# Hybrid decoder step on 8 cores: the scan and attention stage as one written order per engine, gates by Tanh, norm factors by token columns

## The chip, the cores and the metric

One Trainium2 chip, 8 cores, one launch. The prompt batch of 8 sequences and the 128 decode sequences are split evenly: each core handles one prompt sequence of 2048 tokens and 16 decode sequences of 4 tokens (64 tokens, called the samples). The cores exchange nothing. The metric is the device time of the slowest core, in microseconds.

## What is computed

One layer. `h = RMSNorm(x)`; one input projection of 1024 to 7696 columns gives u, v and gate (a spatial-gating MLP), z, xBC and dt (a Mamba-2 mixer), and q and mg (memory attention). The parts that the change touches:

```python
# Mamba-2 scan, 16 heads x 64, 2 groups, chunks of 128 tokens
y_diag = (C B^T * decay) (x dt);  y_off = C h_prev * exp(acum)
h      = h_prev * exp(acum_end) + B^T (x dt * to_end)       # chunk after chunk
y      = (y + d_skip * x) * silu(z)
yg     = y of one group of 512 columns
y      = yg * rsqrt(mean(yg * yg) + 1e-6) * ssm_norm_g       # gated RMSNorm, by group
# memory attention, 4 heads x 256, 256 memory tokens
k, v   = RMSNorm(mem) w_mem_k, RMSNorm(mem) w_mem_v
c_out  = (softmax(q k^T / 16) v) * silu(mg)
```

The three branch outputs, 3072 columns together, go through the output projection, the residual sum and a final RMSNorm. Outputs also are the final scan state, the memory keys and values, the conv tails and the layer-normed v of the samples.

## The kernel before, in words

The kernel is written engine by engine: TensorE (PE), VectorE (DVE), ScalarE (ACT), GpSimd (POOL) and SyncE (SP) each have a program, in order, with semaphores between them. Activations lie transposed in SBUF: `hn` holds h (1024 rows of features in 8 blocks, 2112 token columns), `mix` the 24 blocks of branch output. A projection piece is one block of 128 output features (c) by 512 tokens (q = 0 to 3; q = 4 is the 64 samples): 8 matmuls into one PSUM bank (`project`, the loop at L750), then one ACT or DVE instruction that takes it out of the bank. The weights pass through a ring of 5 slots of 512 KB (`BLOCKS`, each block two c), loaded by POOL (L585) when the block that held the slot is done.

Stages in the order of time: (1) norm, xBC projection with conv, z projection, to 214.9 us. (2) The third phase: scan steps n = 0 to 15 (group 0), among them the memory keys and values (mk, mv, L888), the turned keys (kT) and the q pieces of c = 0 to 3. (3) The fourth phase: scan steps 16 to 31 (group 1), among them the gates mg, q of c = 4 to 7, the attention of 4 heads by 4 token quarters, and the group norms. (4) The v pieces (L1019, Gelu on ACT), layer norm of v on DVE, the spatial weights' setup (`gmlp_setup`). (5) u and gate pieces, sample keys. (6) The output projection (L1137), sample scan and sample values, final norm.

A scan step n: PE `front` turns four blocks of x and one of B, and makes C B^T (L835 to L837), and spreads the decay exponents over 8 heads (L841) into the two banks RB = (5, 6); ACT copies the turned rows (L1944) and takes Exp (L1946, eR); PE `lift` adds the column terms to the same two banks (L853, L854); ACT takes Exp again (L1950, G); DVE copies C B^T (L1452), weighs x (L1456), multiplies G and eR (L1463, L1464); PE `state` makes B^T x (L860), DVE decays and adds the state (L1474, L1477), ACT narrows it to bf16 (L1956); PE `out` makes y (L871, L876) into bank 7, and DVE gates it by silu(z) (L1485). `front` of step n+1 is always issued in front of `state` and `out` of step n.

The order of phases 3 and 4 is made by `third_phase()` and `fourth_phase()`: items in a list, whole pieces, the same list read by PE, DVE and ACT, each taking its own part. A gate item is four projections in a row into banks 0 to 3 (`PROJ`); their four Silu then stand in one burst on ACT (`gated`, L1875), behind the next scan or exp item, in two buffers `mgb` of a head each. In phase 4 the attention scores use the two banks LOW = (0, 1); q pieces, turned shares, attention outputs and norms take the two banks HIGH = (2, 3). The attention of a (head, quarter): scores (L927), DVE row maximum (L1507), ACT four Exp with sums (L2000), DVE shares (L1513, L1516), PE turns them (L936), ACT copies (L2007), PE two output pieces (L944), DVE multiplies each by its gate (L1522). The group norm of 512 tokens: ACT squares 128x2048 (L2017), PE four matmuls with a 128x128 block of ones (L952), ACT Ln and Exp (L2022, L2024) for the factor of each token on all partitions, DVE four multiplies from SBUF (L1530).

POOL between these phases: weight blocks 5 to 21 in order, then a copy of the keys and values to another place (`moved`, L612, L613) behind y of step 15, then blocks 22 to 27. SP stores mk and mv, and loads the spatial weights (L486) when the attention, the last y and the norm of group 0 are done.

Of the kernel before, what the change touches and what calls it, by code (L numbers as in the profile page):

```python
# [85 lines left out]
def build(table):  # L86
# [84 lines left out]
    def bank_bf(b, n=1):  # L171
# [34 lines left out]
    mgb = [mix[:, 4096:8192].rearrange("p (c t) -> p c t", c=2),  # L206
           view(bc0, 4096, BF16).rearrange("p (c t) -> p c t", c=2)]
# [122 lines left out]
    def third_phase():  # L330

        units = [("mk", n, mt) for n in range(2) for mt in range(2)] + [("kT", 0, 0), ("kT", 1, 0)] + [("mv", n, mt) for n in range(2) for mt in range(2)]
        units += [("q", c, q) for c in range(4) for q in range(5)]

        seq, done = [], 0
        for n in range(16):
            seq += [("front", n)] + units[done:done + 1] + [("state", n)]
            upto = max(done + 1, len(units) * (n + 1) // 16)
            seq += units[done + 1:upto] + [("out", n)]
            done = upto  # L340
        return seq

    def fourth_phase():


        def gates(h, cc):
            return [("mg", 2 * h + cc, q) for q in range(4)] + [("gated", 2 * h + cc)]

        def queries(h, cc, *qs):
            return [("q", 2 * h + cc, q) for q in qs]  # L350

        def norm(g, q):

            return [("mean", g, q)] + ([("square", g, q + 1)] if q < 3 else [])

        def F(n):
            return [("front", n)]

        def S(n):
            return [("state", n)]  # L360

        def O(n):
            return [("out", n)]

        seq = F(16) + [("square", 0, 0)] + gates(0, 0) + S(16) + norm(0, 0) + O(16) + F(17) + norm(0, 1) + gates(0, 1) + S(17) + norm(0, 2) + O(17)
        free = [18, 21, 24, 28, 32]
        for h in range(4):
            steps = [x for n in range(free[h], free[h + 1]) for x in (F(n), S(n), O(n))]
            fill = {}
            if h == 0:  # L370
                seq += norm(0, 3)
            if h < 2:
                fill = {("scores", 0): queries(h + 2, 0, 0), ("exp", 0): queries(h + 2, 0, 1), ("scores", 1): queries(h + 2, 0, 2), ("exp", 1): gates(h + 1, 0), ("attend", 1): queries(h + 2, 0, 3),
                        ("scores", 2): queries(h + 2, 0, 4), ("exp", 2): queries(h + 2, 1, 0, 1), ("scores", 3): queries(h + 2, 1, 2), ("exp", 3): gates(h + 1, 1),
                        ("attend", 3): queries(h + 2, 1, 3, 4)}
            elif h == 2:
                fill = {("exp", 1): gates(3, 0), ("exp", 3): gates(3, 1)}
            else:
                fill = {("scores", 0): [("square", 1, 0)], ("exp", 1): norm(1, 0), ("exp", 2): norm(1, 1), ("attend", 2): [("mean", 1, 2)]}

            work = [[("scores", h, 0)], [("exp", h, 0)], [("scores", h, 1)]]
            for q in range(4):
                work += [[("turn", h, q)]] + ([[("exp", h, q + 1)]] if q < 3 else []) + [[("attend", h, q)]] + ([[("scores", h, q + 2)]] if q < 2 else [])
            done = 0
            for k, piece in enumerate(work):
                seq += piece
                upto = len(steps) * (k + 1) // len(work)
                for x in steps[done:upto]:
                    seq += x
                done = upto  # L390
                seq += fill.get((piece[0][0], piece[0][2]), [])
        seq, late = seq + [("square", 1, 3)], []

        order, rest, parts = [], [], 0
        for it in seq:
            if it[0] == "gated":
                assert not rest
                late = [it]
                rest, parts = [("mg", it[1], 4)], 0
                continue  # L400

            parts += it[0] in ("front", "state", "out")
            if parts == 3:
                order += rest
                rest = []
            if it[0] not in ("front", "state", "out", "square", "exp"):
                order += late
                late = []
# [1840 lines left out]
```

## Time and profile before

| | us |
|---|---|
| runs: median of 3 (lowest, highest) | 1059.97 (1055.5, 1139.79) |
| the profiled execution, its own time | 1051.9 |
| span of its slowest core (core 5) | 1050.4 |
| spans of the 8 cores | 1042.7 to 1050.4 |
| PE busy, share of the span | 901.5, 86% |
| DVE busy | 569.2, 54% |
| ACT busy | 564.4, 54% |
| POOL busy | 153.2, 15% |
| mean granted TensorE clock of core 5 | 0.947 |

Times of rows are from the start of core 5's span. Busy time is the time in which at least one instruction of the engine runs; overlapping instructions count once. The granted clock is 1.00 at 2.4 GHz and 0.50 at 1.2 GHz; between them is a mean over a stretch. A matmul's duration includes its way through the array, which the next one overlaps: what a group of matmuls costs is read from its start to the start of what follows it.

### The profile page before, as it was taken

The numbers are of one execution on the slowest core, as the hardware profiler recorded it, in microseconds if no ns is written. First come the engines' busy times: TensorE is split into PE (matmuls) and PEld (weight loads), VectorE is DVE, ScalarE is ACT, GpSimd is POOL, SyncE is SP. The second block draws the span as 40 slices with busy tenths as digits, with TensorE's granted clock in tenths as the row PEclk, the third lists the DMA queues.
The fourth block names the chain that finished last, engine by engine and source line by source line (L and its number), as shares of the span: only waits on it lengthen the run. The fifth ranks groups of instructions, "written<-read, shape, count | busy, mean of one in ns | idle before, by whom it ended". The sixth has DMA issues, their size and how long they took to land.

```text
span 1050.4 us, 18769 instructions; the slowest of 8 cores (1042.7 to 1050.4 us)
## 1 busy us (share of the span) xinstructions
PE 901.5 (86%) x6696; PEld 480.6 (46%) x6696; DVE 569.2 (54%) x968; ACT 564.4 (54%) x902; POOL 153.2 (15%) x184
## 2 busy tenths in 40 slices
PE   3679898978998578877776699999997999999987
PEld 2334445446554234444344344455554445545433
DVE  3688995436774355445558577354345343343242
ACT  3567776366676676757686533455566132323210
POOL 2200001001001000000000023311023033433310
PEclk9899999988998799998888899999999899999988
DMA  9952108219611010303010103695379859999941
GB/s 209 208 69 62 51 1 100 34 31 131 103 22 21 1 21 1 41 1 41 2 21 1 42 1 61 92 138 81 59 116 163 189 140 226 225 226 246 243 131 51
DMA packets 101575, 94.52 MB, mean 90 GB/s; under 512 B 6114, under 2 KB 83714, under 8 KB 101484
## 3 DMA queue, kind: packets, MB, share of 16 engines
q0 software_dynamic: 54832, 43.10, 31.3%
q1 hardware_dynamic: 46652, 50.22, 16.0%
q8 instruction: 56, 0.92, 0.4%
q14 instruction: 35, 0.29, 0.1%
HBM read 116.16 MB, written 20.24 MB: 130 GB/s over the span
## 4 chain that ended last, share of the span: by engine, by line
PE 62%; ACT 11%; DMA 9%; DVE 8%; issue 8%; SPq 1%; POOL 0%; DVEq 0%; ACTq 0%; POOLq 0%
PE pp L750 28%; PE pp L1137 12%; PE pp L1019 4%; DMA ring<-w_in 3%; ACT ar L2000 2%; DMA ar<-st_ssm 2%; DMA ar<-c_utri_s 2%; PE pp L888 1%; PE pp L1045 1%; PE pp L876 1%; DVE mix L1335 1%; DMA o_ssm_s<-ar 1%; PE pp L853 1%; PE pp L854 1%; PE pp L944 1%
## 5 line engine op out<-in xcount | busy, mean ns | idle before, releaser
L750 PE MATMUL pp<-hn,ring 128*128 128x512 bf16 (+1 forms) x1760 | 356.7, 355 | 22.0 <-DMA ring<-w_in 10.2
L750 PEld LDWEIGHTS pp<-hn,ring 128*128 128x128 bf16 x1760 | 151.7, 99 | 189.5 <-issue 39.7
L1335 DVE SCALAR_TENSOR_TENSOR mix<-pp,ar,mix 128x509 f32<-128x509 f32 (+1 forms) x144 | 97.8, 740 | 24.9 <-ACT mix L1819 24.5
L1137 PE MATMUL pp<-hn,mix 128*128 128x512 bf16 (+1 forms) x420 | 96.2, 381 | 0.0
L592 POOL TENSOR_TENSOR ar<-ar 128x1 f32<-128x1 f32 (+1 forms) x53 | 37.4, 706 | 369.2 <-DVE ar L1683 132.9
L1676 DVE TENSOR_TENSOR ar<-pp,ar 128x512 f32<-128x512 f32 (+1 forms) x34 | 23.2, 689 | 109.9 <-PE pp L1137 102.4
L1137 PE MATMUL pp<-ring,mix 128*128 128x512 bf16 (+1 forms) x300 | 73.4, 394 | 5.0 <-DVE mix L1785 3.6
L585 POOL DMA_DIRECT2D ring<-w_in x27 | 23.9, 888 | 310.8 <-PE pp L750 275.4
L1137 PEld LDWEIGHTS pp<-hn,mix 128*128 128x128 bf16 (+1 forms) x420 | 41.7, 99 | 49.9 <-issue 1.2
L1019 PE MATMUL pp<-ring,hn 128*128 128x512 bf16 (+1 forms) x272 | 59.9, 379 | 2.5 <-ACT mix L2022 2.5
L1819 ACT ACTIVATE mix<-pp,ar 128x509 f32<-128x509 f32 (+1 forms) x48 | 37.4, 778 | 43.1 <-PE pp L750 42.9
L1950 ACT ACTIVATE ar<-pp 128x1024 bf16<-128x1024 f32 x32 | 32.8, 1025 | 36.5 <-PE pp L854 36.2
L2101 ACT ACTIVATE hn<-ar 128x1024 bf16<-128x1024 f32 (+1 forms) x17 | 17.9, 1056 | 62.5 <-DVE ar L1676 62.4
L750 PE MATMUL pp<-hn,mix 128*128 128x512 bf16 (+1 forms) x224 | 46.4, 362 | 0.0
L1137 PEld LDWEIGHTS pp<-ring,mix 128*128 128x128 bf16 (+1 forms) x300 | 29.0, 102 | 37.0 <-issue 9.9
L1019 PEld LDWEIGHTS pp<-ring,hn 128*128 128x128 bf16 (+1 forms) x272 | 26.4, 98 | 35.1 <-issue 4.6
L2063 ACT ACTIVATE ar<-pp 128x512 f32<-128x512 f32 (+1 forms) x34 | 20.1, 598 | 39.6 <-PE pp L1019 38.4
L1623 DVE TENSOR_TENSOR ar<-ar 128x512 bf16<-128x512 bf16 (+1 forms) x40 | 15.0, 377 | 40.0 <-ACT ar L1885 38.9
L1863 ACT ACTIVATE mix<-pp 128x512 bf16<-128x512 f32 (+1 forms) x40 | 20.3, 524 | 30.3 <-PE pp L750 30.3
L1463 DVE TENSOR_TENSOR ar<-ar 128x1024 bf16<-128x1024 bf16 x32 | 22.1, 689 | 26.1 <-ACT ar L1950 26.1
L1686 DVE SCALAR_TENSOR_TENSOR ar<-ar 128x1024 f32<-128x1024 f32 (+1 forms) x17 | 27.9, 1640 | 13.8 <-POOL ar L592 13.8
L1530 DVE SCALAR_TENSOR_TENSOR mix<-mix,ar 128x512 bf16<-128x512 bf16 x32 | 21.9, 746 | 24.8 <-ACT ar L2024 20.8
(305 smaller groups left out, 1589.7 us busy)
## 6 DMA issues: line engine op xcount, KB each, us to landing
ring<-w_in POOLq DMA_DIRECT2D x27, 512.0 KB, 10.5
ar<-x_p SPq DMA_DIRECT2D x20, 512.0 KB, 8.5
ar<-ck POOLq DMA_DIRECT2D x16, 512.0 KB, 6.5
ar<-cv POOLq DMA_DIRECT2D x16, 512.0 KB, 9.9
y_p<-ar SPq DMA_DIRECT2D x16, 512.0 KB, 6.9
mix<-x_p SPq DMA_DIRECT2D x12, 512.0 KB, 7.9
ar<-st_ssm SPq DMA_DIRECT2D x22, 256.0 KB, 8.1
o_ssm_s<-ar SPq DMA_DIRECT2D x22, 256.0 KB, 7.5
```

What stands on the lines that cost most here:

```text
L585: e.dma_start(out=wview(kind, n), in_=w_src(kind, n).rearrange("(k p) c -> p k c", p=128)).then_inc(*W.mark(stage, kind, n))
L592: e.tensor_tensor(st[:L, col + 2:col + 3], st[:L, col + 1:col + 2], half_c[:L, :], ALU.pow).then_inc(*(G.mark("v", i) if stage == "v" else ...
L750: ins = e.matmul(bank(b)[:, 0:n], w[:, k, (c % 2) * 128:(c % 2) * 128 + 128], hnT[:, k, lo:lo + n], start=k == 0, stop=k == 7)
L1019: ins = e.matmul(bank(b)[:L], hnT[:, kk, i * 128:i * 128 + L], wpair("v", half, kk), start=kk == 0, stop=kk == 7)
L1137: ins = e.matmul(bank(b)[:L], mixT[:, k, i * 128:i * 128 + L], wout(k, half), start=k == 0, stop=k == 23)
L1335: e.scalar_tensor_tensor(to, row[:, 0:509 + kk] if q == 0 else row[:, kk:kk + 509], cwc[:, c, 1 + kk:2 + kk], to, ALU.mult, ALU.add).then_ ...
L1463: e.tensor_tensor(head3(Gd[n % 2]), head3(Gd[n % 2]), cbm[:, :].unsqueeze(1).to_broadcast([128, 8, 128]), ALU.mult).then_inc(*D.mark("ssd" ...
L1530: ins = e.scalar_tensor_tensor(y, y, cols[:, 4 * g + c:4 * g + c + 1], RS[g][:, 0:n], ALU.mult, ALU.mult)
L1676: e.tensor_tensor(x[:L, half * 512:(half + 1) * 512], bank(ps.of("out", i, half))[:L], x[:L, half * 512:(half + 1) * 512], ALU.add).then_i ...
L1686: e.scalar_tensor_tensor(x[:L, :], x[:L, :], st[:L, c + 2:c + 3], fgain[:L, :], ALU.mult, ALU.mult).then_inc(*D.mark("out", i, "scaled"))
L1819: e.activation(acc[u % 5][:, 0:given(q)[1]], bank(b)[:, 0:512] if q == 0 else bank(b)[:, 3:512], AF.Identity, bias=cwc[:, c, 0:1], scale=c ...
L1950: e.activation(Gd[n % 2][:, :], bank(ps.of("R", n), 2), AF.Exp).then_inc(*A.mark("ssd", n, "G"))
```

## The change

The lists of `third_phase()` and `fourth_phase()` go, and with them the rule that one list serves three engines. In their place stand four written orders, one for each of PE, ACT, DVE and POOL, of smaller pieces: `front` is split into turning (F) and exponent rows (R); the DVE products into two instructions (E, C) placed apart; state decay (d) and sum (h) apart; a projection into two halves of four matmuls (qa, qb, ga, gb); the two attention outputs (A) apart; the norm's multiplies in two pairs (N). Scan steps, memory, q, mg, attention, norms and the first four v tiles (8 half tiles) are woven in one order. The C B^T copy moves from DVE to ACT (K).

A gate is no longer Silu: ACT takes th = Tanh(mg / 2) into one of two fp32 buffers, and DVE takes (th + 1) * mg from the PSUM bank, which is twice silu(mg); the factor 0.5 is put on the values v (and on the sample output). There is one gate buffer of a head instead of two, and the bank is held until DVE has read it.

The group norm: PE sums the squares by 16 matmuls with one column of ones, so the sums stand by token in 4 columns (`token_squares`); DVE scales them (`group_means`), POOL raises them to the power -0.5 (`power`), and PE spreads them over 128 partitions by 4 fp32 matmuls with the identity (`spread`); DVE multiplies from that PSUM bank. Ln and Exp of ACT go.

Two weight blocks change places in the ring order (mg1 and q2, mg2 and q3). A ring slot is freed by the last half projection of its block in the written order. SP's loads of the spatial weights wait for the last gate and for the last sums.

```diff
-    mgb = [mix[:, 4096:8192].rearrange("p (c t) -> p c t", c=2),
-           view(bc0, 4096, BF16).rearrange("p (c t) -> p c t", c=2)]
+    mgb = mix[:, 4096:8192].rearrange("p (c t) -> p c t", c=2)
...
-    def third_phase():
...
-    def fourth_phase():
...
+    PE_SCAN = pieces("""
+        F.0 R.0 z.3 F.1 z.4 mka.0.0 mkb.0.0 mka.0.1 L.0 mkb.0.1 mka.1.0 R.1 mkb.1.0 Y.0 P.0 L.1 mka.1.1 P.1 mkb.1.1 R.2 Y.1 kT.0 L.2 F.2 kT.1 mva.0.0 mvb.0.0
...
+        qa.0.1 R.13 Y.12 P.13 qb.0.1 L.13 qa.0.0 F.14 qb.0.0 R.14 Y.13 F.15 qs.0.4 qa.0.2 L.14 qb.0.2 qa.0.3 R.15 qb.0.3 P.14 Y.14 L.15 F.16 mva.1.1 mvb.1.1
+        N.0.0 R.16 Y.15 B.0.0 ga.0.0 gb.0.0 ga.0.1 gb.0.1 N.0.1 ga.0.3 gb.0.3 qa.5.2 qb.5.2 qa.5.0 qb.5.0 S.0.1 qs.5.4 B.0.1 qa.5.1 qb.5.1 L.16 P.16 S.0.0
...
+        v.0 A.3.1.0 v.1 v.2 A.3.1.1 T.3.2 v.3 A.3.2.0 A.3.2.1 v.4 T.3.3 N.1.2 v.5 A.3.3.0 A.3.3.1 v.6 B.1.2 N.1.3 v.7 B.1.3
+        """)
+
+    ACT_SCAN = pieces("""
+        H.0 X.0 K.0 z.3 X.1 z.4 E.0 mk.0.0 G.0 mk.0.1 E.1 K.1 mk.1.0 G.1 H.1 E.2 mk.1.1 kT.0 H.2 X.2 G.2 K.2 kT.1 mv.0.0 E.3 H.3 mv.0.1 X.3 G.3 K.3 E.4 H.4
...
+    DVE_SCAN = pieces("""
+        d.0 D.0 D.1 mk.0.0 E.0 mk.0.1 C.0 mk.1.0 E.1 h.0 Z.0 C.1 d.1 mk.1.1 h.1 Z.1 E.2 d.2 D.2 mv.0.0 C.2 h.2 mv.0.1 E.3 Z.2 d.3 D.3 C.3 h.3 E.4 Z.3 d.4 D.4
...
+    POOL_SCAN = pieces("""
+        w.11 w.12 w.13 w.14 w.15 w.16 w.17 w.18 w.19 pow.0.0 moved w.20 pow.0.1 w.21 pow.0.2 w.22 w.23 pow.0.3 w.24 w.25 w.26 pow.1.0 pow.1.1 pow.1.2 pow.1.3
+        """)
...
+        def power(g, q):
+            po.wait_ge(*D.at("ynorm", g, q, "ms"))
+            po.wait_ge(*(P.at("ynorm", g, q - 1, "spread") if q > 0 else P.at("ynorm", g - 1, 3, "spread")))
+            e.tensor_tensor(st[:, 64:68], st[:, 60:64], half_c[:, :].to_broadcast([128, 4]), ALU.pow).then_inc(*G.mark("ynorm", g, q))
...
+        def half_projection(kind, c, q, half):
+
+            lo, n = cols_of(q)
+            if half == 0:
+                pe.wait_ge(*loaded(kind, c // 2))
+                take(free[0], (kind, c, q), (A, ("proj", kind, c, q)) if kind == "q" else (D, ("gates", c, q)))
+            w, b = wview(kind, c // 2), ps.of(kind, c, q)
+            for k in range(4 * half, 4 * half + 4):
+                ins = e.matmul(bank(b)[:, 0:n], w[:, k, (c % 2) * 128:(c % 2) * 128 + 128], hnT[:, k, lo:lo + n], start=k == 0, stop=k == 7)
...
         def scores(h, q):
+            free[0] = HIGH
...
+        def token_squares(g, q):
...
+            for i in range(4):
+                for c in range(4):
+                    ins = e.matmul(bank(b)[:, i:i + 1], SQ[:, c * 512 + i * 128:c * 512 + (i + 1) * 128], ones_b[:, 0:1], start=c == 0, stop=c == 3)
...
+        def spread(g, q):
...
+            for i in range(4):
+                ins = e.matmul(bank(b)[:, i * 128:(i + 1) * 128], st[:, 64 + i:65 + i].to_broadcast([128, 128]), ident_f[:, :], start=True, stop=True)
...
+        def memory_gate(c, q):
...
+            e.scalar_tensor_tensor(dst, th[k % 2][:, 0:n], 1.0, bank(ps.of("mg", c, q))[:, 0:n], ALU.add, ALU.mult).then_inc(*D.mark("gates", c, q))
...
-                e.activation(dst, src, AF.Silu).then_inc(*A.mark("proj", kind, c, q))
+                k = MG_PIECES.index((c, q))
+                ac.wait_ge(*P.at("ssd", 15, "front"))
+                ac.wait_ge(*D.at("ssd", 15, "cTe"))
+                if k >= 2:
+                    ac.wait_ge(*D.at("gates", *MG_PIECES[k - 2]))
+                e.activation(th[k % 2][:, 0:n], src, AF.Tanh, scale=0.5).then_inc(*A.mark("gates", c, q))
...
-            e.activation(RS[g], bank(ps.of("ms", g, q)), AF.Ln, bias=eps_c[:, :], scale=1.0 / 512).then_inc(*A.mark("ynorm", g, q, "ln"))
-            after()
-            e.activation(RS[g], RS[g], AF.Exp, scale=-0.5).then_inc(*A.mark("ynorm", g, q, "rstd"))
```

Letters of the orders: F, R, L, P, Y on PE are front, exponent rows, lift, state, out; X, K, E, G, H on ACT are the copies of turned rows and of C B^T, the two Exp, and the narrowed state; D, E, C, d, h, Z on DVE are weighing, the two products, decay, sum and gating; S, T, A are scores, turn, attention output; M, W, O the DVE parts of attention; N and B on PE are `token_squares` and `spread`; f and v the final state and a v half tile; w a weight block.

## Rows read from the trace of the kernel before

**Rows 1.** The page, part 2: 40 slices of 26.3 us, PE busy tenths and granted clock.
```profile
PE   3679898978998578877776699999997999999987
...
PEclk9899999988998799998888899999999899999988
```

**Rows 2.** Windows: stretch, length, busy us of PE, PEld, DVE, ACT, POOL (count), clock, DMA.
```profile
214.90:612.30 397.40, 315.50 (x2488) 178.47 (x2486) 226.69 (x360) 270.39 (x440) 21.84 (x22) 0.91 0.22 32
260.00:310.00 50.00, 48.09 (x482) 28.89 (x481) 36.70 (x64) 34.80 (x51) 2.62 (x3) 1.00 0.49 70
...
612.30:671.70 59.40, 57.67 (x295) 26.54 (x294) 42.54 (x82) 19.10 (x32) 18.71 (x19) 1.00 0.22 38
```

**Rows 3.** Timeline of PE, 275 to 282 us: start, duration of the group, line, shape, count.
```profile
275.23 1.89 PE L750 MATMUL pp<-hn,ring 128*128 128x512 bf16 x8
276.96 0.38 PE L860 MATMUL pp<-ar 128*128 128x512 bf16 x1
...
278.05 0.39 PE L750 MATMUL pp<-hn,ring 128*128 128x64 bf16 x8
278.28 0.39 PE L871 MATMUL pp<-mix,ar 128*128 128x128 bf16 x4
...
279.17 0.40 PE L835 MATMUL pp<-ar,mix 128*128 128x128 bf16 x4
...
279.52 0.61 PE L841 MATMUL pp<-ar 96*128 96x128 bf16 x8
279.97 1.89 PE L750 MATMUL pp<-hn,ring 128*128 128x512 bf16 x8
```

**Rows 4.** Groups of PE by form, 260 to 310 us: busy, mean ns, idle before.
```profile
L750 PE MATMUL pp<-hn,ring 128*128 128x512 bf16 x96 | 22.7, 379 | 0.0
...
L860 PE MATMUL pp<-ar 128*128 128x512 bf16 x9 | 3.4, 377 | 0.7 <-DVE ar L1452 0.7
```

**Rows 5.** Groups by form, 214.9 to 594 us.
```profile
L1875 ACT ACT_TABLE_LOAD x16 | 20.5, 1283 | 1.4 <-PE pp L750 1.1
...
L1530 DVE SCALAR_TENSOR_TENSOR mix<-mix,ar 128x512 bf16<-128x512 bf16 x28 | 19.2, 746 | 24.0 <-ACT ar L2024 20.8 <-ACT mix L2024 3.2
...
L944 PE MATMUL pp<-ar,mix 128*128 128x512 bf16 x64 | 18.5, 405 | 11.3 <-ACT ar L2007 5.7 <-ACT mix L2022 2.5 <-ACT mix L1863 2.3
...
L1452 DVE CAST ar<-pp 128x128 bf16<-128x128 f32 x32 | 9.1, 285 | 28.3 <-ACT ar L1944 28.2
...
L2022 ACT ACTIVATE ar<-pp,ar 128x512 f32<-128x512 f32 x4 | 2.7, 687 | 2.2 <-PE pp L952 2.2
...
L1854 ACT ACT_TABLE_LOAD x1 | 1.3, 1283 | 0.0
```

**Rows 6.** Timeline of ACT, 345 to 349 us.
```profile
344.92 0.69 ACT L1944 COPY ar<-pp 128x640 bf16<-128x640 bf16 x1
345.62 1.28 ACT L1946 ACT_TABLE_LOAD   x1
346.92 1.02 ACT L1946 ACTIVATE ar<-pp 128x1024 bf16<-128x1024 f32 x1
347.84 0.68 ACT L2022 ACTIVATE ar<-pp,ar 128x512 f32<-128x512 f32 x1
```

**Rows 7.** Timeline of PE: small and fp32 matmuls elsewhere in the program.
```profile
101.99 0.35 PE L734 MATMUL pp<-ar,hn 128*128 128x16 bf16 x8
...
172.64 0.67 PE L789 MATMUL pp<-ar,mix 128*128 128x256 f32 x2 [2.69 <-DVE ar L1399]
...
592.74 0.63 PE L985 MATMUL pp<-ar 128*128 128x128 f32 x4 [0.89 <-DVE ar L1477]
```

**Rows 8.** The page, part 6: issues of weight blocks, KB each, us to landing.
```profile
ring<-w_in POOLq DMA_DIRECT2D x27, 512.0 KB, 10.5
```

**Rows 9.** Timeline of DVE in the v stage: two layer norms in a row.
```profile
605.41 1.29 DVE L1279 BATCH_NORM_STATS2 ar<-ar 128x6 f32<-128x512 f32 x2
...
608.14 1.29 DVE L1279 BATCH_NORM_STATS2 ar<-ar 128x6 f32<-128x512 f32 x2
```

More of the change, by code:

```diff
@@ L328, in width @@
         return 64 if i == 16 else 128
-    def third_phase():
[L332 to L341, printed above, removed]
@@ L343, in fourth_phase @@
-    def fourth_phase():
[L346 to L408, printed above, removed]
-            order.append(it)
-            if it[0] in ("state", "front", "square", "exp"):
-                order += late
-                late = []
-        return order
@@ L986, in tensor_program, with v_half @@
             ins.then_inc(*P.mark("ssd", "final", g))
+        def v_half(k, banks):
+            i, half = V_TILES[k // 2], k % 2
+            L = width(i)
+            b = take(banks, ("v", i, half), (A, ("v", i, half)))
+            pe.wait_ge(*loaded("v", 2 * half))
+            pe.wait_ge(*loaded("v", 2 * half + 1))
+            for kk in range(8):
+                ins = e.matmul(bank(b)[:L], hnT[:, kk, i * 128:i * 128 + L], wpair("v", half, kk), start=kk == 0, stop=kk == 7)
+            ins.then_inc(*P.mark("v", i, half))
+        for name, *at in PE_SCAN:
+            if name == "F":
+                front(*at)
+            elif name == "R":
+                exponent_rows(*at)
+            elif name == "L":
+                lift(*at)
+            elif name == "P":
+                state(*at)
+            elif name == "Y":
+                out(*at)
+            elif name[:2] in ("mk", "mv"):
+                memory_rows(name[:2], *at, "ab".index(name[2]))
+            elif name == "kT":
+                keys_to_columns(*at)
+            elif name == "z":
+                project("z", 7, *at, banks=PROJ)
+            elif name in ("qa", "qb"):
+                half_projection("q", *at, "ab".index(name[1]))
+            elif name in ("ga", "gb"):
+                half_projection("mg", *at, "ab".index(name[1]))
+            elif name in ("qs", "gs"):
+                for half in range(2):
+                    half_projection("q" if name == "qs" else "mg", *at, half)
+            elif name == "S":
+                scores(*at)
+            elif name == "T":
+                turn(*at)
+            elif name == "A":
+                attend(*at)
+            elif name == "N":
+                token_squares(*at)
+            elif name == "B":
+                spread(*at)
+            elif name == "f":
+                last_state(*at)
+            elif name == "v":
+                v_half(*at, V4)
         def gmlp_setup(part):
@@ L2067, in sample_keys @@
+        for k in range(V_EARLY, 34):
+            v_half(k)
         def sample_keys(s):
```

484 lines of the change are left out of this document (245 added, 239 removed).

## The prediction

> **What bounds the kernel now.** I read the page's slices first, then windows by stage, then PE's timeline in a dense and in a thin stretch, then the groups by form, and ACT's timeline last. The slices [rows 1] show PE at 9 or more in most of the program, but at 6 to 8 in slices 15 to 23, with a granted clock of 0.8 to 0.9 there: that is the scan and attention stage. By windows [rows 2] the stretch from 214.9 us (the first scan step) to 612.3 us (the eighth v half tile done) takes 397.4 us; PE is busy 315.5 of them at a clock of 0.91, DVE 226.7, ACT 270.4. No engine is full: the stage is bound by engines waiting for each other in turn, and by matmuls that then run part of the time at the lower of the two clock levels. The v stage behind it has PE at 57.7 of 59.4 [rows 2]; what comes after 671.7 us is not touched.
>
> What is PE's own work in those 397.4 us? Prices from start to start at full clock [rows 3]: a projection piece of 8 matmuls of 512 columns 276.96 - 275.23 = 1.73 us; state and lift 278.05 - 276.96 = 1.09; eight of 64 columns 0.23; out 279.17 - 278.28 = 0.89; front 0.35; exponent rows 0.45. So a scan step costs 2.78. Eight matmuls of 256 columns are half a piece, 0.87; an attention output of two of 512 is 0.43; eight turns of 128 columns cost what the exponent rows do, 0.45.
>
> Sum of the new order: 32 steps x 2.78 = 89.0; 64 pieces of q and mg x 1.73 = 110.7; 16 sample pieces x 0.23 = 3.7; two z pieces 2.0; mk and mv 8 x 1.73 = 13.8; turned keys 0.9; scores 16 x 0.87 = 13.9; turns 16 x 0.45 = 7.2; outputs 32 x 0.43 = 13.8; norms 10.6 (below); final state 1; 8 v halves 13.8. Together 280 us. The old order's sum is the same with 8 x 4 x 0.216 = 6.9 for the norms: 277, so PE worked at 277 / 397 = 0.70 of its full pace. 117 us of the stage are idle PE or slow clock. That is what a better order can win, no more.
>
> **The change part by part.** *Norm on PE.* Out go four matmuls of 512 columns per (group, quarter); in come 16 of one column and 4 fp32 ones of 128. No row shows either. Sums: eight of 16 columns last 0.35 us in all [rows 7], so 16 cost at most 0.7 and, as those overlap, 0.42. Spread: four fp32 turns of 128 last 0.63; one fp32 matmul of 256 columns lasts 0.67, so four of 128 up to 1.34 [rows 7]. I take 0.9. Per norm 1.3, eight 10.6 against 6.9: +4 us, bounds 0 to +9.
>
> *ACT.* Out: 35 table loads of 1.283 us between 214.9 and 594 us, in six groups, from 16 at the old gates to a single one [rows 5] = 44.9; eight Ln and Exp at 0.69 and about 0.63 [rows 5] = 10.5. In: 32 C B^T copies at about the 0.285 that DVE took [rows 5] = 9; Tanh to fp32 costs what Ln to fp32 does, 0.69, some 0.09 more than a Silu, 3 us. 270.4 - 44.9 - 10.5 + 9 + 3 = 227: 0.81 of 280.
>
> *DVE.* Out: the C B^T copies, 9.1 [rows 5]; about four layer norms at 608.14 - 605.41 = 2.73 [rows 9], 11, which now stand behind the stage. In: 32 gate products from PSUM at 0.75 (as L1530, [rows 5]) and 8 of the samples at some 0.3, 26; the means, 2. 226.7 - 9.1 - 11 + 26 + 2 = 235: 0.84 of 280. The norm's multiplies read the factor from PSUM instead of SBUF; I keep 0.75 each.
>
> So PE is the longest of three, and none has much room. How near to 280 will it come? The old order has one stretch of fine mixing, 260 to 310 us: 12 pieces and 9 steps [rows 4], 12 x 1.73 + 9 x 2.78 and 16 matmuls of mv and some sample pieces (2.4) = 48.2 of 50 us, with ACT busy 0.70 and DVE 0.73 of it, at clock 1.00 [rows 2]. The new order asks ACT and DVE for these same shares when it runs at 0.87 of PE's pace. I therefore take 0.93 for its first 101 us of work (to the first scores, four free banks): 108 us.
>
> From there q, mg, turns, outputs and norms share two banks for 157 us of PE work, then 23 us of tail use others. Holding times without any waiting for turn: 29 gates x (1.73 + 0.69 + 0.75) = 92; 14 q x 2.42 = 34; 32 outputs x 1.18 = 38; 16 turns x about 1.55 (PE 0.45, and ACT's copy of 1024 columns at 1.1, from 0.69 for 640, [rows 6]) = 25; 6 sums x 0.6 and 7 spreads x 3.9 (PE 0.9, four multiplies 3.0) = 31; 12 sample pieces x 0.5 = 6. That is 226, or 113 per bank, in 116 takings. Each us by which a bank is freed late, on the mean, adds 58 us; up to 0.76 us late costs nothing. I take 1.2 us: 113 + 70 = 183, near 0.86 of PE's pace; the old order showed some 11 us of PE idle over 32 outputs in such banks [rows 5]. Tail 23 / 0.93 = 25. Stage: 108 + 183 + 25 = 316, with 2 us for what follows: 318.
>
> *POOL and weights.* w.18 and w.19 wait for the last mv halves; q2 is wanted N, R, Y, B, three pieces and N later, 0.42 + 0.45 + 0.89 + 0.9 + 5.2 + 0.42 = 8.3 us, and a block takes 10.5 us to land [rows 8] after an issue of about 0.9: 3 us of wait, 2 of them the term just named since B will wait as well. Behind w.19 on POOL stands the first power, so B.0.0 hangs on these issues too; w.20 stands behind the copy of keys and values, and has 18 us of PE work as cover.
>
> *Added waits.* Tanh k waits for the DVE gate k - 2; behind it on ACT stand the Exp of the scan, for which lift and out wait on PE. The mg bank waits for ACT and then DVE, the q bank for ACT alone. Both are in the 1.2 us. SP's loads of the spatial weights start at the last sums, a piece and a spread ahead of the end, so `gmlp_setup` may stop PE for some us; but DVE then has 17 layer norms (46 us) and the setup before it, more than PE's 45 us of v halves, and the u pieces wait for that: +3 us, bounds 0 to +6.
>
> **The sum.** 1050.4 - 397.4 + 318 + 3 = 974.0 us of span; the profiled execution's own time lies 1.5 above its span: 975.5. The median of the runs, 1059.97, is 8.1 above that execution: 983.6. I forecast 984.
>
> **Rivals.** *A, the gain stays in the two banks.* If banks are freed 2.2 to 2.9 us late on the mean, the middle stretch takes 241 to 281 us and the time is 1040 to 1080: no change that can be told. For it: the two banks carry gates that two engines must read in turn, and the spread holds one for 3.9 us. Against it: ACT and DVE at 0.8 of their time make such a mean queue only if the order is badly matched to the real durations; the durations of these rows are steady.
>
> *B, the table loads stay, and it gets slower.* If Tanh needs a table other than the one that holds Exp, ACT's order changes between Tanh and Exp 48 times: 48 x 1.283 = 62 us, ACT 289 us and the longest engine. At the share at which ACT was busy before, 270.4 / 397.4 = 0.68, the stage takes 425 us: 653 (the span without the stage, 1050.4 - 397.4) + 425 + 3 + 9.6 (1.5 and 8.1, as above) = 1091, slower. It decides from a share under 0.73. For it: no row has a Tanh, and Silu and Exp did swap tables each time. Against it: one load serves more than one function where it can; the load at 345.62 us is followed by Exp at 346.92 and by Ln at 347.84 with none between [rows 6], so loads are chosen with a view to what comes. The Trainium skill bears on its chance: "ScalarE: Activation LUTs", section "Table sets: the hidden batching unit", puts tanh and exp in one set, and "ScalarE activation tables: per-element evaluation and per-set limits", section "Table sets in the compiler and the runtime", has loads placed by the longest run that one set serves; the first is shown by no run here, the second agrees with [rows 6]. The first page, "What ACT_TABLE_LOAD costs", also charges a drain, some 2.66 us for each switch. The trace shows none: the load starts 0.01 us after the copy that began at 344.92 ends, and Exp starts 1.30 us after the load [rows 6]. By the page's figure rival B would cost 128 us of ACT, and the loads now there 93 instead of 45; I go by the row.
>
> *C, better than forecast.* At 0.95 of PE's pace throughout, the stage takes 295 us and the time is 653 + 295 + 9.6 = 958.
>
> **How the numbers follow.** The forecast's case (stage 293 to 373 with its tail) has 0.80, A 0.10, B 0.06, C beyond its end 0.04. The range 955 to 1036 holds 0.80. Faster by over 2% (about what a measurement of this kernel can tell from no change) means under 1039: 0.84; within 2% 0.09; slower 0.07.
>
> **What would show it.** Right: some 2 or 3 table loads instead of 35 between the first scan step and the first Gelu; that stretch to the eighth v half some 318 us, with a granted clock over 0.95; ACT busy near 227 and DVE near 235 in it; PE's remaining idle ended mostly by instructions that free banks 2 and 3; unchanged spans before 214.9 and after the last layer norm. Wrong: PE idle at weight blocks or at `spread` in long pieces; many table loads; a clock still at 0.9; or a v stage that grows by more than 6 us.

## The result, and the profile after

The changed kernel takes 981.04 us (median of 4 runs, 979.02 to 1103.26) beside 1057.74 of the kernel before on the same chip (a median of 4, one run more than in its table above): a ratio of 0.9285, 95% interval 0.9262 to 0.9308. The profiled execution took 980.76 us, with a span of 979.1 us on its slowest core, core 6. One run, the 1103.26, fell in a slower state in which the cores of one die show a lower clock (0.80 to 0.82 for 0.97); medians in us count such runs, ratios are formed without them.

The page of the changed kernel, part 2, answers to [rows 1] (40 slices of 24.5 us):

```profile
PE   2688889898899999999996999999997999999886
...
PEclk9899999999999999999997999999998999999999
```

The thin stretch of slices 15 to 23 is gone. What is left there is one dent, slice 22 (514 to 539 us), where the granted clock falls as well. The windows of core 6, with the columns of [rows 2]: from the first scan step to the first scores, the whole stage to the end of the eighth v half, its part from the first scores on, and from there to the first u taken out by ACT.

```profile
218.90:331.10 112.20, 102.20 (x1023) 66.36 (x1037) 74.70 (x115) 81.78 (x128) 15.96 (x15) 0.98 0.47 68
218.90:522.50 303.60, 282.95 (x2585) 174.18 (x2623) 228.09 (x355) 218.56 (x418) 25.76 (x26) 0.99 0.26 36
331.10:522.50 191.40, 180.75 (x1563) 107.82 (x1586) 153.39 (x240) 136.78 (x290) 9.80 (x11) 1.00 0.13 18
522.50:594.00 71.50, 61.92 (x289) 29.15 (x290) 53.41 (x103) 16.61 (x28) 22.05 (x23) 0.90 0.26 48
```

The same last stretch before the change (core 5), its eighth v half ending with PE at 610.5 us, 1.8 us ahead of the 612.3 that the prediction used:

```profile
610.50:668.10 57.60, 57.60 (x282) 26.89 (x281) 43.56 (x84) 16.14 (x27) 18.38 (x19) 1.00 0.17 33
```

The account of the two spans follows from these rows. The first scan step starts 4.0 us later (218.9 for 214.9), the stage takes 303.6 for 395.6 (610.5 - 214.9), so 92.0 less; the v stage 71.5 for 57.6, 13.9 more; the rest 979.1 - 594.0 = 385.1 for 1050.4 - 668.1 = 382.3, 2.8 more. The sum is -71.3, the difference of the spans. The slowest core is another one in each kernel, which matters for the two small terms: by medians over the 8 cores the start moves by 0.8 us only, and the last stretch gets shorter by 3.9 (table below). Either way the scan stage gave more than was forecast, and the v stage took a part of it back.

Groups by form in the stage, 218.9 to 522.5 us, of the changed kernel (they answer to [rows 5] and the prices of [rows 3] and [rows 7]):

```profile
L1526 DVE SCALAR_TENSOR_TENSOR mix<-ar,pp 128x512 bf16<-128x512 f32 x32 | 21.8, 684 | 9.7 <-ACT ar L1906 9.4 <-issue 0.2
...
L1906 ACT ACTIVATE ar<-pp 128x512 f32<-128x512 f32 x32 | 19.2, 600 | 22.6 <-PE pp L910 21.0 <-DVE mix L1526 1.4
L1558 DVE SCALAR_TENSOR_TENSOR mix<-mix,ar,pp 128x512 bf16<-128x512 bf16 x27 | 18.9, 741 | 2.4 <-PE pp L955 2.4
...
L1981 ACT CAST ar<-pp 128x128 bf16<-128x128 f32 x32 | 8.9, 277 | 1.4 <-DVE ar L1477 1.4
...
L1986 ACT ACT_TABLE_LOAD x1 | 1.3, 1283 | 0.0
L2056 ACT ACT_TABLE_LOAD x1 | 1.3, 1283 | 0.0
```

Two table loads are left in the stage, one for the first Exp and one for the first Gelu. In between Exp, Tanh, Square and Copy ran some 281 us under one load, from 224.9 to 506.2 us. That agrees with the Trainium skill, "ScalarE: Activation LUTs", section "Table sets: the hidden batching unit", which has tanh and exp in one set.

The waits of PE from the first scores to the eighth v half, the five longest (us in total, times, longest):

```profile
PE pp L910 <- DVE mix L1545: 2.0, 4, 0.5
PE pp L910 <- DVE mix L1526: 1.5, 3, 0.7
PE pp L947 <- DVE mix L1526: 1.2, 1, 1.2
PE pp L852 <- ACT ar L1986: 1.2, 2, 0.8
PE pp L938 <- DVE mix L1558: 0.6, 1, 0.6
```

Four of the five are takings of banks 2 and 3 that an attention multiply (L1545), a gate product (L1526) or a norm multiply (L1558) on DVE had not yet freed. They are short: PE idles 10.7 of 191.4 us.

PE's timeline behind the last norm shows where the v stage lost its time:

```profile
519.44 1.05 PE L955 MATMUL pp<-ar 128*128 128x128 f32 x8
520.33 0.54 PE L947 MATMUL pp<-ar 128*128 128x1 bf16 x16
520.73 1.89 PE L974 MATMUL pp<-ring,hn 128*128 128x512 bf16 x8
523.64 1.13 PE L955 MATMUL pp<-ar 128*128 128x128 f32 x8 [1.02 <-DVE mix L1558]
529.42 1.08 PE L1022 MATMUL pp<-ar 128*128 128x128 f32 x4 [4.65 <-DMA ar<-gm_bs]
534.36 1.09 PE L1022 MATMUL pp<-ar 128*128 128x128 f32 x4 [3.86 <-ACT ar L2056]
...
535.24 9.08 PE L974 MATMUL pp<-ring,hn 128*128 128x512 bf16 x32
...
547.06 7.08 PE L974 MATMUL pp<-ring,hn 128*128 128x512 bf16 x32
```

and the same place before, where the eighth v half, the setup and the ninth v half stand without a gap:

```profile
610.52 1.04 PE L994 MATMUL pp<-ar 128*128 128x128 f32 x8
611.39 7.07 PE L1019 MATMUL pp<-ring,hn 128*128 128x512 bf16 x32
```

From the end of the eighth half (520.73 + 1.73 = 522.46) to the start of the ninth PE now takes 12.8 us, before 0.9; and the first four halves behind that take 9.08 us instead of 7.07, as the clock has fallen (0.78 granted from 535.24 to 544.25 us). 11.9 + 2.0 = 13.9: the whole loss. ACT's timeline tells what the second wait of PE waited for:

```profile
517.73 0.60 ACT L2056 ACTIVATE ar<-pp 128x512 f32<-128x512 f32 x1
533.62 1.09 ACT L2056 ACTIVATE ar<-pp 128x512 f32<-128x512 f32 x2 [15.29 <-DMA o_ssm_p<-ar]
```

The Gelu of the seventh v half goes into the buffer in which the final state waits to be stored. The two stores stand on SP behind six loads for the spatial weights, and these now wait for the sums of the last norm. What of the 13.9 us hangs on this order is tried below.

### The profile page after: what moved, and what is told of

Same layout as the page of the kernel before. It is cut to its first block, busy times and chain, and to the rows that moved or that the text cites. A ratio compares the mean times of both kernels' runs of the same rounds, so it can differ in the third digit from the quotient of the medians.

```text
span 979.1 us, 19186 instructions; the slowest of 8 cores (965.3 to 979.1 us)
## 1 busy us (share of the span) xinstructions
PE 872.1 (89%) x6748; PEld 480.3 (49%) x6856; DVE 578.4 (59%) x984; ACT 513.2 (52%) x882; POOL 161.3 (16%) x192
## 4 chain that ended last, share of the span: by engine, by line
PE 65%; DMA 14%; DVE 8%; issue 7%; ACT 4%; SPq 1%; POOL 0%; DVEq 0%; ACTq 0%; POOLq 0%
PE pp L745 19%; PE pp L910 11%; PE pp L1158 10%; PE pp L974 5%; DMA o_ssm_s<-ar 4%; DMA ring<-w_in 4%; PE pp L1149 2%; DMA o_ssm_s<-mix 2%; DMA o_mk<-mix 2%; PE pp L876 2%; PE pp L1066 1%; DVE mix L1356 1%; PE pp L922 1%; PE pp L852 1%; PE pp L938 1%
## 5 line engine op out<-in xcount | busy, mean ns | idle before, releaser
L745 PE MATMUL pp<-hn,ring 128*128 128x512 bf16 (+1 forms) x1085 | 226.1, 358 | 17.1 <-DMA ring<-w_in 10.8
L910 PE MATMUL pp<-hn,ring 128*128 128x512 bf16 (+1 forms) x621 | 122.0, 340 | 6.7 <-DVE mix L1545 2.0
L974 PE MATMUL pp<-ring,hn 128*128 128x512 bf16 (+1 forms) x272 | 62.6, 388 | 0.0
L745 PE MATMUL pp<-hn,mix 128*128 128x512 bf16 (+1 forms) x220 | 45.3, 356 | 0.4 <-issue 0.2
L1492 DVE TENSOR_TENSOR ar<-ar 128x512 f32<-128x512 f32 x32 | 21.9, 687 | 27.1 <-ACT ar L1997 26.9
L721 PE MATMUL pp<-ar,mix 128*128 128x128 bf16 (+1 forms) x152 | 13.4, 241 | 26.6 <-DVE mix L1349 11.9
L1991 ACT ACTIVATE ar<-pp 128x1024 bf16<-128x1024 f32 x32 | 33.0, 1032 | 7.6 <-PE pp L853 7.3
```

Source lines behind the costliest of these rows:

```text
L745: ins = e.matmul(bank(b)[:, 0:n], w[:, k, (c % 2) * 128:(c % 2) * 128 + 128], hnT[:, k, lo:lo + n], start=k == 0, stop=k == 7)
L910: ins = e.matmul(bank(b)[:, 0:n], w[:, k, (c % 2) * 128:(c % 2) * 128 + 128], hnT[:, k, lo:lo + n], start=k == 0, stop=k == 7)
L974: ins = e.matmul(bank(b)[:L], hnT[:, kk, i * 128:i * 128 + L], wpair("v", half, kk), start=kk == 0, stop=kk == 7)
L1492: e.tensor_tensor(head3(hs), head3(hs), dec[:, i, g * 8:g * 8 + 8].unsqueeze(2).to_broadcast([128, 8, 64]), ALU.mult).then_inc(*D.mark("ss ...
L1991: e.activation(Gd[n % 2][:, :], bank(ps.of("R", n), 2), AF.Exp).then_inc(*A.mark("ssd", n, "G"))
```

## The experiments

Stages are read as medians over the 8 cores of each profiled execution, since the start of the first scan step moves by some 10 us from core to core (210.4 to 221.0 us in the changed kernel). "Scan": first to last turning of x. "Scores": first turning to first scores. "v to u": first v matmul to the first u taken out by ACT. "Stage": first turning to that u. "End": from there to the end of the core's span.

```
                            scan   scores  v to u  stage   end
before                      350.5  151.6   74.3    447.5   384.8
changed                     270.1  112.0   89.3    373.8   380.9
changed, second profile     270.4  112.3   88.3    373.6   380.1
stores first                269.9  111.8   86.5    370.6   379.7
Silu in the new order       314.9  112.3   88.7    419.1   381.3
Tanh in the old order       339.1  151.9   73.9    435.9   382.5
two banks early             275.8  117.7   89.1    378.9   381.2
PE longer                   284.3  118.4   89.3    388.9   380.7
DVE longer                  280.0  116.7   89.2    383.9   380.3
ACT longer                  277.1  117.8   88.6    379.7   380.7
stores first, setup late    269.9  111.9   85.0    369.2   384.0
and layer norms early       269.9  111.9   84.6    369.0   380.5
and free banks              270.3  112.2   79.7    364.3   387.8
```

The second profile of the changed kernel shows how far such medians repeat: 0.2 us for the stage, 1.0 for "v to u".

**Which part carries the gain: the Silu put back.** The changed kernel with

```diff
-                e.activation(th[k % 2][:, 0:n], src, AF.Tanh, scale=0.5).then_inc(*A.mark("gates", c, q))
+                e.activation(th[k % 2][:, 0:n], src, AF.Silu).then_inc(*A.mark("gates", c, q))
...
-            e.scalar_tensor_tensor(dst, th[k % 2][:, 0:n], 1.0, bank(ps.of("mg", c, q))[:, 0:n], ALU.add, ALU.mult).then_inc(*D.mark("gates", c, q))
+            e.scalar_tensor_tensor(dst, th[k % 2][:, 0:n], 0.0, th[k % 2][:, 0:n], ALU.add, ALU.add).then_inc(*D.mark("gates", c, q))
```

> The new order, but ACT takes Silu of the gate instead of Tanh, and DVE doubles it, at the same place and of the same shape. Some 48 table loads of 1.283 us come back on ACT, 62 us in the scan stage. Theory (the order carries the gain; ACT has about 80 us of room in 304): most of it is taken up by idle time of ACT, the stage grows by 10 to 30 us, time 991 to 1011. Rival (the loads carry the gain): the stage grows by 50 us or more, time over 1031.

It took 1029.09 us, 0.9678 of before (0.9615 to 0.9742); the stage is 45.3 us longer than with Tanh, all of it behind the first scores, where most gates are. The theory missed and the rival was nearly met. Its groups, 200 to 620 us, show the loads:

```profile
L1906 ACT ACT_TABLE_LOAD x24 | 30.8, 1283 | 12.3 <-PE pp L910 11.8
L1986 ACT ACT_TABLE_LOAD x9 | 11.5, 1283 | 0.2
L1991 ACT ACT_TABLE_LOAD x9 | 11.5, 1283 | 0.9 <-PE pp L853 0.8
L2023 ACT ACT_TABLE_LOAD x7 | 9.0, 1283 | 1.0 <-DVE ar L1531 0.9
```

Beside the load for Gelu, which both have, these are 49 where the changed kernel has one: 48 x 1.283 = 61.6 us more of ACT, and 45 of them reach the end of the stage. The window of its slowest core from the first scan step to the end of the eighth v half has ACT busy 280 of 348.6 us:

```profile
229.80:578.40 348.60, 300.62 (x2622) 175.75 (x2619) 230.01 (x355) 280.07 (x466) 25.69 (x26) 0.97 0.22 32
```

ACT's timeline around one of the loads:

```profile
404.89 0.60 ACT L1906 ACTIVATE ar<-pp 128x512 f32<-128x512 f32 x1
405.50 1.28 ACT L2023 ACT_TABLE_LOAD   x1
406.80 0.47 ACT L2023 ACTIVATE ar<-pp,ar 128x256 bf16<-128x256 f32 x1
```

A change of table costs 406.80 - 405.49 = 1.31 us here. The Trainium skill ("ScalarE: Activation LUTs", section "What ACT_TABLE_LOAD costs") adds a drain and comes to 2.66 us; these rows show none, and the measurement decides.

**The Tanh alone.** The kernel before, with Tanh and a DVE product in place of Silu, in the old order (the factor 0.5 put on the values, and the bank held until DVE has read it, as in the change):

```diff
-                e.activation(dst, src, AF.Silu).then_inc(*A.mark("proj", kind, c, q))
+                e.activation(dst, src, AF.Tanh, scale=0.5).then_inc(*A.mark("proj", kind, c, q))
...
+            e.scalar_tensor_tensor(dst, dst, 1.0, bank(ps.of("mg", c, q))[:, 0:n], ALU.add, ALU.mult).then_inc(*D.mark("gates", c, q))
```

> The kernel before, with the gates by Tanh on ACT and one multiply on DVE in the place of the burst of Silu, nothing else (the tanh is rounded to bf16 ahead of the multiply). The loads between Exp and Silu go, those between Exp or Tanh and Ln stay: some 10 to 16 instead of 35. Theory (the order carries the gain): at most the 25 us of loads that went come off, and 9 us of them are paid back as the banks are held for DVE: time 1035 to 1055. Rival (the loads carry the gain): time under 1010.

1050.0 us, 0.9835 of before (0.9781 to 0.989), as the theory has it; that it is faster at all is clear, that it is faster by 2% is not. 13 table loads are left between 200 and 620 us, where the kernel before has 38 (the largest two of its groups):

```profile
L2036 ACT ACT_TABLE_LOAD x5 | 6.4, 1283 | 3.8 <-PE pp L952 3.7
L1889 ACT ACT_TABLE_LOAD x3 | 3.8, 1283 | 0.1
```

25 loads fewer are 32 us of ACT, but the stage is only 11.6 us shorter. So the four corners of the stage are 447.5 (neither), 435.9 (Tanh alone), 419.1 (order alone) and 373.8 (both): alone the parts give 11.6 and 28.4, 40.0 together; as a pair they give 73.7. The missing 33.7 us is neither's own. The old order bunches the gates, which bounds the number of table changes (38 loads); the new order spreads them, which raises that number when they are Silu (50 in the same window), and it pays in full only when a change of function costs no load. "Order" stands here for all of the change but the function: the pieces and their order, the norm by token columns without Ln, and the copy of C B^T on ACT. These were not tried apart, so their shares in the 28.4 and the 33.7 us are not shown.

**Which engine sets the pace.** Three kernels, each with about 20 us more work on one engine and the same result: the state matmul four times, DVE's weighing twice, ACT's narrowing of the state twice.

```diff
+            for again in range(3):
+                e.matmul(bank(b), xsbm[n % 2][:, 512:640], xdtE[n % 2][:, :], start=True, stop=True)
```

> After, with the state matmul of each scan step issued four times instead of once (the result is the same): 32 x 3 more matmuls of 512 columns, at 0.216 us each 20.7 us more work for PE, none for the others. Read by the time from the first turning of x to the first u evacuation on ACT, 373.8 us in the changed kernel (median of its cores). Theory, PE is the engine whose length sets the stage: it grows by 18 to 23 us. Rival, the engines wait for each other in turn and PE's idle time takes the work up: under 10 us.

> After, with DVE's weighing of x done twice in each scan step (the result is the same): 32 x about 0.7 us, 22 to 25 us more work for DVE, none for the others. Read by the same stretch, 373.8 us. Theory, PE sets the stage and DVE (0.75 busy) has room: it grows by 4 to 10 us. Rival, DVE's place in the chain of turns counts as much as PE's: 15 us or more.

> After, with ACT's narrowing of the state done twice in each scan step (the result is the same): 32 x about 0.62 us, 20 to 23 us more work for ACT, none for the others. Read by the same stretch, 373.8 us. Theory, PE sets the stage and ACT (0.72 busy) has room: it grows by 3 to 8 us. Rival, ACT's place in the chain of turns counts as much as PE's: 14 us or more.

The times were 990.1, 988.26 and 982.66 us (0.9393, 0.9356 and 0.9321 of before; intervals 0.9349 to 0.9437, 0.9311 to 0.9401, 0.928 to 0.9363). The added groups, by form, one kernel each:

```profile
L860 PE MATMUL pp<-ar 128*128 128x512 bf16 x96 | 26.0, 379 | 0.2 <-issue 0.2
```

```profile
L1472 DVE TENSOR_TENSOR ar<-ar 128x512 bf16<-128x512 bf16 x32 | 21.9, 685 | 3.5 <-ACT ar L1978 3.1 <-issue 0.2
```

```profile
L1997 ACT CAST ar<-ar 128x512 bf16<-128x512 f32 x32 | 19.9, 623 | 9.3 <-DVE ar L1499 9.1
```

PE: 15.1 us of 20.7 come out (0.73), between theory and rival. DVE: 10.1 of 21.9 (0.46), at the upper edge of its theory. ACT: 5.9 of 19.9 (0.30), inside it. PE weighs most, but it isn't alone. Some half of the added work lies ahead of the first scores, and the two halves of the stage differ: to the first scores PE adds 6.4, DVE 4.7 and ACT 5.8 us, behind them 8.7, 5.4 and 0.1. In the front half ACT is in the chain about as much as PE; in the changed kernel itself the longest waits of PE there are for ACT's second Exp (L840 behind L1991, 4.3 of 10.0 us idle). Behind the first scores ACT has room, and DVE has some. Each of the three kernels lengthens one place of the scan step; other places were not tried.

**Is it the two banks?** The changed kernel with only banks 2 and 3 for memory, q, gate and norm pieces from the start, instead of four until the first scores:

```diff
-        free = [PROJ]
+        free = [HIGH]
```

> The changed kernel, but the memory, q, gate and norm pieces ahead of the first scores take turns on two banks instead of four. Theory of the prediction (two banks hold PE up, each late freeing counts): that stretch, 107 us with four banks, takes 118 us or more, time 990 or more. Rival (two banks are enough where the order keeps ACT and DVE close behind): the stretch stays within 4 us, time 979 to 986.

990.55 us, from four runs between 978.13 and 1001.3 (0.925 of before, 0.9196 to 0.9303). By the ratio, which is no higher than the changed kernel's 0.9285, no cost is shown in the whole time. By the profile the part up to the first scores grew by 5.7 us, 5% of it, between theory and rival. So a pair of banks more or less is worth something, but little. The other direction, more banks behind the first scores, wasn't tried: the scores hold the other two there.

**The v stage.** First the two stores of the final state moved ahead of the six loads on SP (the same lines, earlier):

```diff
+        for g in range(2):
+            sp.wait_ge(*A.at("ssd", "final", g))
+            e.dma_start(out=o_ssm_p[4 * g:4 * g + 4].rearrange("a p n -> p a n"), in_=fin[g].rearrange("p (a n) -> p a n", a=4)).then_inc(*O.mark("ssm"))
         sp.wait_ge(*D.at("attn", 3, 3, "m", 1))
         sp.wait_ge(*P.at("ssd", 31, "yT"))
```

> The changed kernel with one move on SP: the two stores of the final state stand ahead of the six loads of the spatial weights, not behind them. Theory: the 15.3 us for which ACT waited ahead of the seventh v half are the wait for these stores, which stand on SP behind loads that wait for the last sums; without it the layer norms on DVE bind the v stage, which falls from 71.5 us to 57 to 61, and the time from 981 to 967 to 971. Rival: the v stage is long because PE waits for the loads themselves (4.65 us) and DVE has 17 layer norms to do after the scan anyway; then the time stays within 977 to 982.

ACT's wait of 15.3 us is gone, but "v to u" fell by 2.8 only. The time was 982.61 us (0.9284 of before, 0.924 to 0.9327), the changed kernel's ratio. Its five runs spread from 967.78 to 1002.1 us, though, and the profiled one, 967.78, lies below every run of the changed kernel (976.35 and more): what the move is worth in the whole time is not settled. In the v stage the theory missed, since PE's timeline still has stops, the long ones now for DVE's last norm multiplies:

```profile
520.72 1.13 PE L955 MATMUL pp<-ar 128*128 128x128 f32 x8 [1.02 <-DVE mix L1558]
524.82 1.94 PE L1022 MATMUL pp<-ar 128*128 128x128 f32 x8 [2.98 <-DVE mix L1558]
526.55 9.03 PE L974 MATMUL pp<-ring,hn 128*128 128x512 bf16 x32
```

Next the setup's three parts two v tiles later as well (`if k in (5, 7, 9)` for `(3, 5, 7)`, on PE and DVE):

> After, with the two stores of the final state ahead of the loads of the spatial weights on SP, and the three parts of their setup on PE and DVE two v tiles later each. Read by the time from the first v matmul to the first u evacuation: 89.3 us in the changed kernel, 86.5 with the stores alone. Theory, after the last norm DVE's layer norms and setup (some 62 us without a gap) set the end, and PE's waits at the setup (some 5 us) only leave DVE without v tiles in between: 81 to 84 us. Rival, the setup's waits lie beside DVE's work: 86 to 88 us.

85.0 us, between the two; 972.41 us, 0.9203 of before (0.9149 to 0.9258). Then the statistics of three layer norms, `n`, put into DVE's waits in the scan's order (and left out of the loop behind it):

```diff
-        O.3.2.0 O.3.2.1 m.1.2 O.3.3.0 O.3.3.1 N.1.2.0 m.1.3 N.1.2.1 N.1.3.0 N.1.3.1
+        n.0 O.3.2.0 O.3.2.1 m.1.2 n.1 O.3.3.0 O.3.3.1 N.1.2.0 m.1.3 N.1.2.1 n.2 N.1.3.0 N.1.3.1
```

> After, with the stores of the final state ahead of the loads of the spatial weights, their setup two v tiles later, and the statistics of the first three layer norms moved ahead of the last norm multiplies in DVE's order, where DVE waits for PE anyway. Read by the time from the first v matmul to the first u evacuation: 89.3 us in the changed kernel, 85.0 without the moved statistics. Theory, DVE's work behind the last norm sets the end of the v stage: 3 x 1.85 us go from there, 79 to 82 us, and the kernel takes 5 us less than with stores and setup alone, some 0.915 of before. Rival, PE's 26 remaining v halves set it, or the moved statistics make the last norms later: 84 to 87 us.

84.6 us, 0.4 less, which is within the 1.0 that two profiles of one kernel differ by: the theory that DVE's layer norms set the end fell. 973.34 us, 0.9206 of before (0.916 to 0.9251); the changed kernel itself, beside it on the same chip, 977.9 us:

> The changed kernel without an edit, beside the last one on the same chip. Theory: 0.925 to 0.932 of before, as on the first chip, and 89 us from the first v matmul to the first u evacuation. Rival, the ratio hangs on the chip by more than 0.4 per cent: outside of that.

0.9287 of before (0.925 to 0.9325), as the theory has it. PE's timeline of core 5 of the layer norm kernel shows what was left:

```profile
520.01 9.53 PE L974 MATMUL pp<-ring,hn 128*128 128x512 bf16 x32 [3.40 <-DVE mix L1558]
529.38 1.04 PE L1022 MATMUL pp<-ar 128*128 128x128 f32 x8
530.26 7.07 PE L974 MATMUL pp<-ring,hn 128*128 128x512 bf16 x32
```

The ninth v half takes a bank that the last spread holds until the multiplies have read it. The last kernel only turns the ring of banks on, so that it takes bank 4:

```diff
+        ps.turn[SEVEN] += (4 - ps.turn[SEVEN]) % 7
         for k in range(17):
```

> After, with the three edits of the layer norm experiment, and the ninth v half put into bank 4 instead of a bank that the last spread still holds: PE's wait of 3.4 us for the last norm multiplies goes, and nothing else is changed. Read by the time from the first v matmul to the first u evacuation: 84.6 us before this edit. Theory, PE sets the end of the v stage, and its stop costs twice: 3.4 us of wait and 2.4 us of the lower clock behind it (four v tiles' halves take 9.5 us there, 7.1 later): 78 to 80 us, and four halves behind the last spread at a granted clock over 0.95. Rival one, only the wait goes: 81 to 82 us. Rival two, DVE's layer norms take the end over: 83 us or more.

79.7 us, as the theory has it, and the stop and the long stretch behind it went together (its slowest core, 5):

```profile
520.86 1.13 PE L955 MATMUL pp<-ar 128*128 128x128 f32 x8 [1.02 <-DVE mix L1559]
521.83 7.07 PE L974 MATMUL pp<-ring,hn 128*128 128x512 bf16 x32
```

and the window of these four halves has the granted clock (the third column from the end) at 1.00:

```profile
521.83:528.90 7.07, 7.07 (x36) 3.34 (x34) 6.44 (x14) 1.79 (x3) 1.24 (x3) 1.00 0.70 77
```

So it was mostly PE's stops, with the clock behind them, that made the v stage long, and not the number of layer norms on DVE. From the end of the eighth half (519.7) to the first u (580.4) this core takes 60.7 us, for 71.5 in the changed kernel and 57.6 before: 10.8 of the 13.9 us are won back, the other 3.1 stay open. The time, however, did not follow: 971.77 us, 0.9206 of before (0.9172 to 0.924), the same as the two kernels ahead of it. The stage is 4.7 us shorter, and the stretch from u to the end 387.8 us instead of 380.5. Windows of core 0 in that stretch, first of the layer norm kernel, then of the last one, show the DMA engines 0.99 to 1.00 of the time busy (the last column but one):

```profile
800.00:900.00 100.00, 99.36 (x787) 51.50 (x786) 39.39 (x53) 29.58 (x44) 39.38 (x40) 1.00 1.00 249
```

```profile
800.00:900.00 100.00, 92.36 (x693) 47.23 (x704) 36.40 (x47) 28.21 (x42) 34.56 (x36) 0.97 0.99 227
```

In the last kernel PE is 7.0 us less busy in this window, and from 780 to 900 us it waits 6.3 us for sample states (L1238 behind ACT's L2164), which ACT narrows as their loads land; in the layer norm kernel that wait is 0.4 us. From 590 us on it is 3.4 to 7.7 us on the 8 cores, for 0.4 to 5.8. So these loads come later than PE wants them, and that the transfers take back what the v stage wins is likely. It was not tried, and why fewer bytes move at the same busy share (227 GB/s for 249) is open. Nor is it beyond doubt with one profile each, on two chips: "end" is 379.7 to 384.0 in the other kernels with the new order, which differ in nothing there.

The three kernels with the stores first and the setup late are the best versions by their ratios, some 0.9% under the changed one (0.9203 to 0.9206 against 0.9285 and 0.9287), with a stage that is 4.6 to 9.5 us shorter. The interval of the last, up to 0.924, ends below both of the changed kernel's, which begin at 0.9262 and 0.925; those of the other two, up to 0.9258 and 0.9251, reach just into the second of them.

## Why the prediction came out as it did

The time was forecast at 984 and measured at 981, but two terms of the sum missed in opposite directions and nearly cancel, so that its closeness is in part luck. Up to the point at which the prediction ended the stage, 1.8 us behind the eighth v half, it took 303.6 + 1.8 = 305.4 us for 318; the v stage, with the same 1.8 us taken off, 69.7 us for 55.8 + 3 = 58.8. That is -12.6 and +10.9. Two smaller ones do the same: the start and the last stretch of the slowest core were 4.0 and 2.8 us longer, and the median lies 1.9 us above the span (981.04 - 979.1), not the 1.5 + 8.1 = 9.6 that were added.

- **The bound.** That the stage loses its time to turns and clock, not to a full engine, held: PE's idle time fell from 82 us to 21, the clock rose from 0.91 to 0.99, and PE works at 280 / 303.6 = 0.92 of its pace.
- **Table loads, norm, durations.** Two loads, for 2 or 3. ACT 218.6 us for 227, DVE 228.1 for 235. The sums took 520.73 - 520.33 = 0.40 for 0.42, the spread 520.33 - 519.44 = 0.89 for 0.9. The gate product took 0.68 for 0.75, Tanh 0.60 for 0.69, the copy of C B^T 0.277 for 0.285, the norm multiply 0.74 for 0.75.
- **To the first scores:** 112.2 us on core 6 for 108, a pace of 101 / 112.2 = 0.90 where 0.93 was taken. The lengthened kernels show what was not weighed: ACT is in the chain there about as much as PE.
- **The middle in two banks, a step that missed.** 183 + 25 + 2 = 210 us were forecast, 191.4 + 1.8 = 193.2 measured. The prediction let the turns at the two banks, freed 1.2 us late, set the pace of this stretch; the runs show that PE itself nearly does. It idles 10.7 of the 191.4 us at a clock of 1.00, and with a longer PE, whose added work is in another bank, 8.7 us come out here of some 10.4 (an estimate: 16 steps of 3 x 0.216). With a tail of 23 to 25 us the middle took 166 to 168 for PE's own 157; by the prediction's own formula that would be banks freed some 0.94 us late on the mean, (167 - 113) / 58, an inference, as the lateness itself was not measured.
- **POOL and weights.** 2 to 3 us of wait at q2's block were forecast; PE waited for no weight block in the stage. Nor did the spread wait for POOL's power there.
- **The v stage, the step that failed.** +3 us, 0 to 6, because DVE's layer norms would be the long part anyway. It is +13.9 from the end of the eighth half; growth by more than 6 us was one of the prediction's own signs of being wrong. The prediction saw that SP's loads wait for the last sums, but not what stands behind them in SP's order (the two stores, and by them a Gelu on ACT and a bank for PE), nor that the last spread holds a bank that the ninth v half takes, nor the clock behind a stop. That DVE bounds the stage was wrong too: its norms moved ahead changed 0.4 us, PE's stop removed 4.9.
- **Rivals.** A needed banks that are freed 2.2 us late or more, far from what came. B didn't occur, but its mechanism was made, in the kernel with Silu: 49 loads for its 48, yet 1029 us for its 1091. Its size was wrong, because ACT was busy 0.68 of the time before, and B took that share as a limit; with the loads in the new order ACT has 280 of 348.6 us, 0.80. C (0.95 of PE's pace) came about half true: the stage took 305.4 us, between the 318 of the forecast and C's 295, and the v stage took back most of what that gave.
- **A silence.** The prediction priced the stage as a whole and said nothing of what the function or the order would give alone. They hang together: 33.7 of the 73.7 us come only from both.

## What to carry to other kernels

An order that weaves engines finely and a choice of functions that share a table belong together: price them as a pair, since each alone may give little. When a step is moved later on a queue, list everything behind it on that queue and follow each to a buffer and a bank; here two stores that nobody had touched cost an ACT stop of 15 us, of which 2.8 reached the end of the stage. And read each stage's term by itself: a total can agree while two of its terms are off by more than 10 us.

## What the runs showed of the hardware

- A stop of PE can cost more than its length. Behind a wait of 3.40 us, four v halves took 9.53 us; without the wait 7.07. In the changed kernel, behind waits of 4.65 and 3.86 us, 9.08. The granted clock in that stretch of the layer norm kernel, 520 to 530 us, and 0.3 us later:

```profile
520.00:530.00 10.00, 9.98 (x38) 4.35 (x39) 6.34 (x12) 2.15 (x4) 2.06 (x2) 0.75 0.28 34
530.30:537.30 7.00, 7.00 (x35) 3.04 (x32) 6.26 (x14) 1.79 (x3) 1.03 (x1) 1.00 0.00 0
```

  1.00 is the higher of the two levels, and 0.75 a mean over both. Not every stop does this: before the change, PE stops ahead of five v halves for 2.48 us on core 5 and runs them at the higher level, and for 2.02 us on core 0, where they take 1.69 us more (granted clock 1.00 and 0.84). What decides is not shown here.

```profile
601.89 8.79 PE L1019 MATMUL pp<-ring,hn 128*128 128x512 bf16 x40 [2.48 <-ACT mix L2022]
597.39 10.48 PE L1019 MATMUL pp<-ring,hn 128*128 128x512 bf16 x40 [2.02 <-ACT mix L2022]
```

- 16 matmuls of one column cost PE 0.40 us in all, about what the prediction has for two of 512 columns (0.43).
